# A hybrid encoder layer: cross-attention weights multiplied into the memory keys and values, output projections started inside the delta net, smaller clearings

## What was changed

1. The query projection goes. `wk` = w_cq x keys is made once (16 products of four 256-column matmuls, beat 3, `pe_wk`), and the scores of a tile are `h` x `wk`, with the 1/16 folded into `wk`. `vw` = values x w_co is made once (16 products of two matmuls, beat 5, `pe_vw`), and the transposed probabilities times `vw` are the projected output. w_cq comes in transposed, and the values are made transposed.
2. "mid" works by tiles of 128 tokens throughout and has 24 beats; the stages of a tile are 0, 2, 4, 5, 6 and 8 beats behind its output projection. Transposes use two banks in turn. Six tiles, not seven, of gate and up products fill its end, in beats 16 to 23.
3. The output projections of the first two tiles are issued in the last beats of the delta net; the tiles run in the order 1, 2, 3, 0, 4, ... 15. w_out, w_cq, the gain vectors and the first tiles of `x` are loaded inside the delta net, and w_co at the start of "mid".
4. The padded convolution rows are cleared at their ends only, and `Vb` and `Sb` are cleared while the convolution still runs; buffers are laid out anew for it.

```diff
         for g in range(MB):
...
+                if on(g, C_AT):
+                    t = g - C_AT
+                    pe.wait_ge(m_te, TNO[("tp", t)] + 1)
+                    if t == 0:
+                        pe.wait_ge(m_wa, 8)
+                        pe.wait_ge(m_wd, 8)
+                    else:
+                        pe.wait_ge(m_s2, t)
                     for c in range(8):
                         for hf in range(2):
-                            ins = pe.matmul(out=bank(2 * pair_c(c_) + hf), lhsT=mixT[:, c, TS[c_]], rhs=wco[:, c, CS[hf]], start=c == 0, stop=c == 7)
+                            ins = pe.matmul(out=bank(2 * PC + hf), lhsT=mixT[:, c, XS[t]], rhs=vw[:, c, CS[hf]], start=c == 0, stop=c == 7)
                     ins.then_inc(m_c, 1)
...
-                if on(g, 6):
-                    u = g - 6
-                    pe.wait_ge(m_qa, u + 1)
-                    mid_q(pe, u, 1)
-                if on(g, 9):
-                    u = g - 9
-                    pe.wait_ge(m_te, TNO[("tp", u)] + 1)
-                    for dc in range(2):
-                        for mt in range(2):
-                            ins = pe.matmul(out=bank(4 + dc), lhsT=vc[:, mt, TS[2 * (u % 4) + dc]], rhs=PTb[u % 2][:, mt, :], start=mt == 0, stop=mt == 1)
-                    ins.then_inc(m_v, 1)
...
-                    for i in range(4):
-                        for dc in range(2):
-                            ins = pe.matmul(out=pbig[2][:, 256 * i:256 * i + 256], lhsT=qcb[u % 4][:, dc, TS[i]], rhs=kcT[:, 2 * (u % 4) + dc, :], start=dc == 0, stop=dc == 1)
...
+                if on(g, S_AT):
+                    t = g - S_AT
+                    pe.wait_ge(m_te, TNO[("t2", t)] + 1)
...
+                        pe.wait_ge(m_p, t)
                     for c in range(8):
                         for hf in range(2):
+                            ins = pe.matmul(out=bank(2 * PS + hf), lhsT=mixT[:, c, XS[t]], rhs=wk[:, c, CS[hf]], start=c == 0, stop=c == 7)
+                    ins.then_inc(m_s, 1)
+                if g == 3:
+                    pe_wk(pe)
...
+        def pe_wk(pe):
+
+            pe.wait_ge(d_wcq, 16)
+            pe.wait_ge(m_s1, 2)
+            for n in range(16):
+                if n >= 2:
+                    pe.wait_ge(m_kd if n % 2 else m_ka, n // 2)
+                for i in range(2):
+                    h = 2 * (n % 2) + i
+                    for dc in range(2):
+                        ins = pe.matmul(out=bank(2 + n % 2)[:, 256 * i:256 * i + 256], lhsT=wcqT[:, 2 * h + dc, TS[n // 2]], rhs=kcT[:, 2 * h + dc, :], start=dc == 0, stop=dc == 1)
+                ins.then_inc(m_k, 1)
+
+        def pe_vw(pe):
+
+            pe.wait_ge(d_wco, 32)
+            pe.wait_ge(m_s1, 4)
+            for n in range(16):
+                mt, h, hf = n // 8, (n // 2) % 4, n % 2
+                if n >= 2:
+                    pe.wait_ge(m_wd if n % 2 else m_wa, n // 2)
+                for dc in range(2):
+                    ins = pe.matmul(out=bank(4 + hf), lhsT=vcT[:, 2 * h + dc, TS[mt]], rhs=wco[:, 2 * h + dc, CS[hf]], start=dc == 0, stop=dc == 1)
+                ins.then_inc(m_w, 1)
...
             elif r == 18 and s_ >= 8:
                 m = n - 16
+                if m == 15:
+                    pe_out(pe, 1)
                 pe.wait_ge(o_y, m + 1)
...
                 ins.then_inc(o_t, 1)
+                if m == 14:
+
+                    pe.wait_ge(o_e, 14)
+                    pe_out(pe, 0)
...
-                pool.memset(xbp[i], 0.0).then_inc(cv_z, 1)
+                pool.memset(xbp[i][:, 0:2], 0.0)
+                pool.memset(xbp[i][:, S_LEN + 2:S_LEN + 4], 0.0).then_inc(cv_z, 1)
...
-            pool.sem_inc(ph["pool"], 1)
-            begin(pool, "dnp")
+
+            pool.wait_ge(cv_mm, 48)
             pool.memset(Vb, 0.0).then_inc(s_z, 1)
             for d_ in range(2):
                 pool.memset(Sb[d_][0], 0.0).then_inc(s_z, 1)
             pool.sem_inc(ph["pool"], 1)
+            pool.sem_inc(ph["pool"], 1)
             begin(pool, "dn")
+            for q in range(2):
+                pool.dma_start(out=wo_at[q * 64:(q + 1) * 64], in_=w_out[q * 256:(q + 1) * 256, :].rearrange("(j d) n -> d j n", d=64)).then_inc(d_wo, 16)
...
-                pool.dma_start(out=wo[:, 4:8, :], in_=w_out[512:1024, :].rearrange("(h p) n -> p h n", p=128)).then_inc(d_wo, 16)
+                pool.dma_start(out=wo_dn, in_=w_out[512:1024, :].rearrange("(h p) n -> p h n", p=128)).then_inc(d_wo, 16)
+                pool.dma_start(out=wcqT, in_=kview(w_cqt, 0, D)).then_inc(d_wcq, 16)
...
+            begin(sp, "dn")
+            sp.wait_ge(d_wo, 48)
+            sp.wait_ge(e_gm, NU)
+            sp.wait_ge(e_kq, NU)
+            sp.dma_start(out=gpost, in_=gains["g_mix_post"].partition_broadcast(128)).then_inc(d_gp, 16)
+            sp.dma_start(out=x1[0], in_=x_d[XS[0], :]).then_inc(d_r[0], 16)
+            sp.wait_ge(e_ex, NU)
+            sp.dma_start(out=gcpre, in_=gains["g_cross_pre"].partition_broadcast(128)).then_inc(d_g3, 16)
```

More of the change, by code:

```diff
@@ L80, in view, with place @@
         return v
+    def place(self, off, shape, dt):
+        esz = 2 if dt == BF16 else 4
+        n = 1
+        for s in shape[1:]:
+            n *= s
+        nb = n * esz
+        assert off % 64 == 0 and nb % 4 == 0
+        v = self.ap[:, off // 4:(off + nb) // 4]
+        if dt != F32:
+            v = v.bitcast(dt)
+        if len(shape) == 3:
+            v = v.rearrange("p (a b) -> p a b", a=shape[1])
+        elif len(shape) == 4:
+            v = v.rearrange("p (a b c) -> p a b c", a=shape[1], b=shape[2])
+        return v
     def release(self, *names):
@@ L229, in build_program @@
         A.release("hT", "xbp0", "xbp1", "dwb0", "dwb1", "rtmp0", "rtmp1", "wsl0", "wsl1")
+        A_off = {k: A.live[k][0] for k in ("mixT", "kqT", "kcT", "vc", "gbc")}
+        assert A_off == {"mixT": 77824, "kqT": 138304, "vc": 182848, "kcT": 186944, "gbc": 214336}
+        assert A.live["ktok"][0] == 121920 and A.live["vtok"][0] == 61440
         Dx = [A.alloc("Dx%d" % i, [128, 512], F32) for i in range(2)]
@@ L240, in build_program @@
         Vb = A.alloc("Vb", [128, 14, 4, 128], BF16)
+        Sb = [[A.alloc("Sb%d%d" % (i, j), [128, 4, 128], BF16) for j in range(2)] for i in range(2)]
+        assert A.live["Vb"][0] + 14336 <= 49152 and all(A.live["Sb%d0" % i][0] + 1024 <= 49152 for i in range(2))
         Yb = [[A.alloc("Yb%d%d" % (i, j), [128, 4, 128], BF16) for j in range(2)] for i in range(3)]
@@ new lines, in build_program @@
+        wcqT = at(KQ0 + 16384, [128, 8, D], BF16)
+        X1AT = [KQ0 + 12288] + [4096 * p for p in range(15)]
+        x1 = [at(o, [128, D], F32) for o in X1AT]
+        gpost = at(KQ0 + 8192, [128, D], F32)
+        wco = at(28672, [128, 8, D], BF16)
+        etmp, etmp2 = at(61440, [128, D], F32), at(65536, [128, D], F32)
+        hb1 = [at(69632 + 2048 * i, [128, D], BF16) for i in range(2)]
+        hb2 = [at(73728 + 2048 * i, [128, D], BF16) for i in range(2)]
+        Pb = [at(A_off["gbc"] + 2048 * i, [128, 4, 256], BF16) for i in range(2)]
@@ new lines, in build_program @@
+        mjunk = at(110592, [128, D], BF16)
+        sg = [at(112640, [128, 512], BF16), at(171072 + 8192, [128, 512], BF16)]
+        wk = at(121920, [128, 8, D], BF16)
+        gcpre, gcpost = at(171072, [128, D], F32), at(171072 + 4096, [128, D], F32)
+        vw = at(191040, [128, 8, D], BF16)
+        gfpre = at(191040 + 16384, [128, D], F32)
+        h3T = mixT
+        wg = [at(KQ0 + 16384 + 4096 * i, [128, 8, 2, 128], BF16) for i in range(4)]
+        aT = [at(182848 + 2048 * i, [128, 1024], BF16) for i in range(4)]
@@ new lines, in build_program @@
+        aT += [at(171072 + 9216, [128, 1024], BF16), at(191040 + 20480, [128, 1024], BF16)]
+        aT += [at(121920 + 2048 * i, [128, 1024], BF16) for i in range(8)]
+        aT += [at(191040 + 2048 * i, [128, 1024], BF16) for i in range(8)]
+        wdn = [at(o, [128, 2, D], BF16) for o in (171072, 69632, 171072 + 4096, 65536, 191040 + 16384, 73728)]
+        wd0 = [(wo_dn, 0, 4), (wo_at, 4, 4), (at(KQ0 + 8192, [128, 2, D], BF16), 8, 2)]
+        wd = [w_[:, i, :] for w_, _, n_ in wd0 for i in range(n_)] + [wdn[i // 2][:, i % 2, :] for i in range(12)]
@@ L431, in dve_ep, with fills @@
             dve.scalar_tensor_tensor(out=tmp, in0=ep_pair(k), scalar=rs, in1=gbc, op0=ALU.mult, op1=ALU.mult).then_inc(ep_st, 1)
[L437 to L448, removed]
-        NFI = len(FILL) // 2
[L451 to L461, removed]
+        ORD = [1, 2, 3, 0] + list(range(4, 16))
+        POS = [ORD.index(t) for t in range(NT)]
+        XS = [slice(128 * t, 128 * t + 128) for t in ORD]
+        H3_FIRST = max(POS[t] for t in range(8))
+        O_AT, T2_AT, S_AT, TP_AT, C_AT, T3_AT = 0, 2, 4, 5, 6, 8
+        MB = 16 + T3_AT
+        PO, PS, PC = 0, 1, 2
+        FILL = [(16, PO), (17, PO), (18, PO), (19, PO), (20, PS), (21, PO), (22, PS), (22, PO), (22, PS), (22, PO), (23, PS), (23, PO)]
```

(136 more changed lines are left out.)

278 lines of the change are left out of this document (67 added, 211 removed).

## What the kernel has to compute

```python
mix = jnp.concatenate([attn_o, dn_o], axis=-1) @ w_out     # window attention and gated delta net
x = x + _rms_norm(mix, g_mix_post)
c = _memory_cross_attention(_rms_norm(x, g_cross_pre), _rms_norm(mem, g_mem), w_cq, w_ckv, w_co)
x = x + _rms_norm(c, g_cross_post)
f = _swiglu(_rms_norm(x, g_ffn_pre), w_gate_up, w_down)    # D_FF = 2816
x = x + _rms_norm(f, g_ffn_post)

def _memory_cross_attention(h, mem_n, w_q, w_kv, w_o):     # 4 heads of 256, m = 256 memory tokens
    q = (h @ w_q).reshape(b, s, 4, 256)
    kv = mem_n @ w_kv
    k, v = kv[..., :1024].reshape(b, m, 4, 256), kv[..., 1024:].reshape(b, m, 4, 256)
    p = softmax(einsum('bqhd,bkhd->bhqk', q, k) * 256 ** -0.5)
    o = einsum('bhqk,bkhd->bqhd', p, v).reshape(b, s, 1024)
    return o @ w_o
```

## Baseline

| | us |
|---|---|
| time, median of 3 runs (lowest to highest) | 1488.85 (1488.49 to 1489.68) |
| span of the profiled execution, slowest core | 1486.1 |
| spans of all cores in it | 1478.3 to 1486.1 |
| busy: PE, ACT, DVE, POOL | 1258.2, 667.7, 620.5, 481.5 |
| share of PE in the chain that ended last | 61% |

### Profiler output for the unedited kernel

How to read it: one execution, slowest core, us unless ns; L and a number is a source line. 1 busy time by engine, 2 the same in 40 slices (tenths; PEclk the granted TensorE clock), 3 DMA queues, 4 the chain that set the end, 5 groups by cost and what they waited for, 6 DMA issues and landing times.

```text
span 1486.1 us, 24618 instructions; the slowest of 8 cores (1478.3 to 1486.1 us)
## 1 busy us (share of the span) xinstructions
PE 1258.2 (85%) x8144; PEld 660.5 (44%) x8271; DVE 620.5 (42%) x999; ACT 667.7 (45%) x1364; POOL 481.5 (32%) x400
## 2 busy tenths in 40 slices
PE   0399897899969998875687887679899999999997
PEld 0145322444437877763233443334344443444443
DVE  5465311534438888883344565443211111211111
ACT  2234495656429998883434564547211111111111
POOL 1034303243238889994321222212011122000022
PEclk9999999999989999997898999889999999999999
DMA  9862300341000000006751003032578311454011
GB/s 203 153 143 58 57 16 12 51 64 29 1 1 3 2 3 3 2 2 126 172 100 42 15 15 58 2 57 43 85 114 121 64 57 57 73 82 73 15 57 57
DMA packets 55848, 85.02 MB, mean 57 GB/s; under 512 B 24074, under 2 KB 37654, under 8 KB 55598
## 3 DMA queue, kind: packets, MB, share of 16 engines
q0 software_dynamic: 25952, 46.44, 20.6%
q1 hardware_dynamic: 29774, 36.99, 9.0%
HBM read 116.54 MB, written 8.59 MB: 84 GB/s over the span
## 4 chain that ended last, share of the span: by engine, by line
PE 61%; ACT 13%; POOL 8%; issue 8%; DVE 6%; DMA 4%; ACTq 0%; POOLq 0%; DVEq 0%; SPq 0%
PE pb L573 17%; PE pb L585 10%; PE pb L753 6%; PE pb L408 5%; PE pb L812 4%; ACT arena L1028 3%; DMA arena<-arena 3%; PE pb L678 2%; PE pb L900 2%; PE pb L401 2%; DVE arena L1351 2%; ACT arena L995 2%; POOL arena L1557 2%; ACT arena L1050 2%; POOL arena L1614 2%
## 5 line engine op out<-in xcount | busy, mean ns | idle before, releaser
L573 PE MATMUL pb<-arena 128*128 128x512 bf16 x1160 | 256.3, 381 | 6.5 <-DVE arena L431 3.5
L573 PEld LDWEIGHTS pb<-arena 128*128 128x128 bf16 x1184 | 116.2, 98 | 146.6 <-issue 8.4
L1327 DVE TENSOR_TENSOR arena<-pb,arena 128x512 bf16<-128x512 f32 x88 | 57.3, 686 | 235.8 <-ACT arena L1024 235.8
L585 PE MATMUL pb<-arena 128*128 128x512 bf16 x690 | 151.5, 379 | 0.7
L1024 ACT ACTIVATE arena<-pb 128x512 bf16<-128x512 f32 x88 | 48.4, 594 | 225.8 <-PE pb L573 210.7
L1150 ACT CAST arena<-pb 128x512 bf16<-128x512 f32 x224 | 124.2, 603 | 15.2 <-PE pb L904 11.0
L408 PE MATMUL pb<-arena 128*128 128x512 bf16 x313 | 72.1, 390 | 61.8 <-DMA arena<-arena 61.4
L900 PE MATMUL pb<-arena 128*128 128x128 bf16 x896 | 86.8, 219 | 23.4 <-DVE arena L1456 18.9
L585 PEld LDWEIGHTS pb<-arena 128*128 128x128 bf16 x704 | 68.9, 98 | 83.1
L1600 POOL DMA_DIRECT2D arena<-w_gu x40 | 21.6, 540 | 228.8 <-PE pb L573 200.6
L753 PE MATMUL pb<-arena 128*128 128x512 bf16 x376 | 85.6, 384 | 7.1 <-POOL arena L1510 6.7
(11 more groups left out here) (224 smaller groups left out, 2392.6 us busy)
## 6 DMA issues: line engine op xcount, KB each, us to landing
arena<-w_gu POOLq DMA_DIRECT2D x44, 512.0 KB, 6.2
arena<-x SPq DMA_DIRECT2D x32, 512.0 KB, 4.6
out<-arena SPq DMA_DIRECT2D x16, 512.0 KB, 2.6
arena<-w_inr POOLq DMA_DIRECT2D x6, 1024.0 KB, 19.1
arena<-w_ckv POOLq DMA_DIRECT2D x4, 1024.0 KB, 10.5
arena<-w_dn POOLq DMA_DIRECT2D x7, 512.0 KB, 8.7
arena<-w_cq POOLq DMA_DIRECT2D x1, 2048.0 KB, 21.0
arena<-w_co POOLq DMA_DIRECT2D x2, 1024.0 KB, 10.3
```

Source lines behind the costliest of these rows:

```text
L573: ins = pe.matmul(out=bank(B + 2 * a_ + nn), lhsT=w_[:, c, a_, :], rhs=h3T[:, c, CS[tg * 2 + nn]], start=c == 0, stop=c == 7)
L585: ins = pe.matmul(out=ep_pair(k)[:, CS[hf]], lhsT=aT[c][:, TS[tt]], rhs=wd[c][:, CS[hf]], start=c == 0, stop=c == NFF - 1)
```

## On the chip

Run time went down by 6.1%.

| | before | after |
|---|---|---|
| time, median of 5 runs (lowest to highest), us | 1488.85 (1487.21 to 1489.72) | 1397.66 (1396.17 to 1399.22) |
| ratio, 95% interval | | 0.9388 (0.9375 to 0.9401) |
| span of the profiled execution, slowest core | 1486.1 | 1394.6 |
| first matmul of the stage's output projections | 695.7 | 679.5 |
| first matmul of the plain feed-forward loop | 1064.4 | 966.0 |

The kernel is 91.2 us faster. The spans differ by 91.5 us, and the last three lines split that. The stage is counted here from its first output projection, which in the kernel after is issued inside the delta net: it starts 16.2 us earlier, takes 82.2 us less (286.5 in place of 368.7), and the feed-forward part behind it takes 6.9 us more.

A forecast was written before the change was run, and what follows sets the result against it. It took TensorE and in-beat waits on short ScalarE, VectorE and GpSimd chains as the bound between delta net and feed-forward. Stage minus 57 us, with the clearings minus 68, from 1488.85: 1421 us, 8 in 10 between 1398 and 1449.

The forecast's parts named there:

- how much idle time comes back: Between delta net and feed-forward: 23 of TensorE's 77 us idle return, through vanished query round trips and 24 beats, not 32.
- the vanished round trips: In each beat of the stage: the query round trips go; counted with the fewer beats in one 23 us.
- TensorE's work: In the stage: one product replaces query projection, scores and value product, two weight products are added; 22 us less.
- The moved tile: One filled feed-forward tile less in the stage moves 7 us behind it: neutral.
- The early output projections and the gain vectors: Two projections run in delta net gaps and the 8.2 us wait for g_cross_pre goes: 12 us for both.
- The clearings: Delta net's 6.1 us memset runs under the convolution; some 5 of 6.7 us waiting for the padded rows' memset go.

## Review

### Why the prediction was wrong: the idle time that came back was taken at half its size

The prediction was 1421 us with a range of 1398 to 1449; the kernel took 1397.66 us, 91.2 us less than before where 68 were forecast. Three differences make up the 91.5 us between the two profiled spans: TensorE's busy time between the delta net and the feed-forward loop, less a moved tile, 27.7 us (forecast 22); its idle time there, 47.6 us (forecast 23); and the first output projection coming 16.2 us earlier (forecast 23 for the early projections, the gain vectors and the clearings). So the idle time carries the miss, with some busy time beside it, and the last term was too high.

**The main cause of the result.** Between the delta net and the feed-forward loop TensorE had been idle for 77.3 of 368.7 us; after the change it is idle for 29.7 of 286.5 us. This 47.6 us, more than half of the gain, together with 34.6 us of busy time makes the stage 82.2 us shorter. One part of the idle time was separated by giving the new kernel the old beat offsets (scores 8, cross output 13 and last transposes 15 beats behind the output projection in place of 4, 6 and 8): it took 1422.86 us, 25.2 us more, with 48.6 us idle. So 18.9 us of the idle time are the depth of the pipeline. The other 28.7 us are what the two kernels differ in at nearly equal depth, 20.1 of them in the beats in which the pipeline empties. The query projection, the value product, their copies and the units of four tiles lie in them, but no run prices these one by one, and taking the value product and its copy out of the kernel before gave back only 5.4 us of idle time. In the code both parts come from one step: with the weights multiplied into the keys and values a tile of 128 tokens needs no neighbour, while a query unit needed four tiles, and so the pipeline can be shallow and its beats be three blocks of 3.6 us with transposes between. How shallow the kernel before could have been made was not tried.

**The step that failed: how much idle time comes back.** The prediction expected 23 of 77 us. It was 47.6. It rested on the statement that nearly all beats would hold enough matmuls to cover their chains. That held in the ten full beats of the new kernel, with 0.4 us of idle time in 112.1 us, and not in the other fourteen, which fill and empty the pipeline: they hold the 29.3 us that are left, 9.3 us of it at the two weight products. The prediction named the vanished round trips and the 24 beats in place of 32, but put one number to both, 23 us, without working it out from either; the lower depth alone was worth 18.9 us.

**TensorE's work: minus 22 us forecast, held.** At nearly equal depth the busy time fell by 27.6 us, of which some 7 are the tile of gate and up products moved behind the stage; that leaves 21. The two weight products took 10.1 and 8.9 us, forecast 10 and 7. The moved tile cost 6.9 us behind the stage (428.6 us against 421.7), forecast 7. What the forecast lacked is that less idle time also raises the clock: the mean granted clock of the stage went from 0.92 to 0.96, and with the old offsets 7.0 us more busy time were needed for the same work (263.8 against 256.8).

**The early output projections and the gain vectors: minus 12 us forecast, missed.** With both projections back in the stage the kernel took 1401.1 us, only 3.4 us more. The two projections took 8.6 us at the end of the delta net, and the delta net's last transposes, whose input was ready at 683.7 us, stood behind them in TensorE's order until 688.0 us; so part of what they saved in the stage they cost ahead of it. The load of g_cross_pre, from issue to landing 8.2 us before, was taken for a wait that could go. But VectorE's first operation in the stage also needed ScalarE's row scales, ready at 702.3 us in the kernel before, and began at 704.3 us: the load held it up for 2.0 us at most. After the change it began 0.5 us behind them. The load itself was issued at 675.3 us, 21 us earlier than before, but took 16.2 us, with the 2 MB of w_cq in flight beside it; what it would take without them was not tried.

**The clearings: minus 11 us forecast, 8.0 measured:** with the old clearings put back alone the new kernel took 1405.69 us. The delta net started 9.0 us earlier. TensorE's wait ahead of it fell from 9.0 to 2.1 us, a little more than the 6 forecast. Of the 6.7 us ahead of the convolution 2.7 stayed, where 5 were to go; the profile puts what is left down to VectorE's queue.

**A wait in a row is not its price.** The kernel before showed 24.4 us of TensorE's idle time ahead of the scores, put down to the copy of the value product. With that product and its copy left out, the kernel before became only 13.7 us faster: the wait fell to 3.4 us, and the one ahead of the transposes of the probabilities rose from 19.2 to 35.5 us. In the other direction, the new kernel with four extra matmuls for each tile and a copy of 1.0 us that the scores wait for had 67.1 us more of waiting there, and its scores took 95.1 us busy in place of 57.9.

**Not the cause:** the second bank for the transposes. With one bank the new kernel took 1397.04 us in one run.

### What to carry to other kernels

Where a weight can be multiplied once into a small fixed operand, count the idle time beside the matmuls: copies no longer stand inside a beat, and the pipeline needs less depth. Here 47.6 us of idle time came back beside some 21 us of matmuls, 18.9 of them by the depth. Count a pipeline's idle time by beats (full ones, and those that fill and empty it), and not by the sum over its waits: taking one wait away showed it again at the next engine. A full beat that is covered has little to spare: four more matmuls for each tile, 0.9 us, made a full beat 2.1 us longer. Work put early into another stage can stand in front of that stage's own last step.

### What the runs showed of the hardware that was not expected

**VectorE and GpSimd hold each other up.** In the kernel after VectorE's scaling of rows that lie in SBUF took up to 3.60 us, and 1.28 us as its median; the same operation with one input in PSUM never took more than 1.29 us, and in the kernel before neither did. GpSimd's second addition of a tile took 3.12 us on average in the full beats, and never more than 2.40 us before. Their timeline at the start of the stage:

```profile
695.54 1.28 DVE L1360 SCALAR_TENSOR_TENSOR arena<-pb,arena 128x1024 f32<-128x1024 f32 x1 [2.60 <-POOL arena L1564]
...
696.97 2.34 POOL L1564 TENSOR_TENSOR arena<-arena 128x1024 f32<-128x1024 f32 x1 [1.54 <-DVE arena L1360]
697.36 3.03 DVE L1360 SCALAR_TENSOR_TENSOR arena<-arena 128x1024 bf16<-128x1024 f32 x1 [0.53 <-ACT arena L1059]
```

The slow one began 0.4 us after GpSimd's addition. Four small multiplications of the probabilities, 0.28 us each otherwise, took 3.62 us together from 809.1 us on, beside an addition that began at 809.7 us, and in the full beats they averaged 0.63 us. The Trainium skill, in "GPSIMD Engine Reference", section "Specifications", says that GpSimd's SBUF interfaces are shared with VectorE, with contention where VectorE has two SBUF inputs or runs in a two-port mode. This trace agrees: 3.03 us against 1.28 with two inputs in SBUF. Here VectorE had idle time to pay for it: it was busy for 98.0 of the 112.1 us of the full beats, in which TensorE was idle for only 0.4.

**The clock falls in a pause of 4.8 us.** In the run with the added copy the scores took 6.48 us right behind such a pause and 3.62 us in the kernel after; most of its matmuls of 512 columns took 631 ns in place of 379, and the granted clock was 0.50 in the 3.3 us behind one such pause, the lower of the two levels, 2.4 and 1.2 GHz, and 0.86 over the stage. The four matmuls ahead of the pause ran at 1.00. The Trainium skill, in "TensorE: Matmul & The Clock Gate", Part 1, says that a gate behind the 2.4 GHz source passes half the pulses when the array has been less busy, and all when it has been busy; this run agrees. It makes idle time dearer than its length: there the 61 us more of idle time came with 52 us more of busy time, of which the added matmuls were 16.
